# adaLN rows turned in 32x32 blocks by VectorE, one load and several products reordered, and a reshaped last residual in a two-layer inference step

### What does this kernel compute?

```python
for i in range(DEPTH):
    shift, scale, gate = jnp.split(c @ ada_w[i] + ada_b[i], 3, axis=-1)   # adaLN
    h = rmsnorm(x, norm_pre[i]) * (1.0 + scale[:, None, :]) + shift[:, None, :]
    if i < N_A:
        y, S_i, sh_i = rwkv7_time_mix(h, ...)       # 16 heads of 64, state 64x64
    else:
        c_kv, k_pe = shared_kv(x, c, pos, *kv_p)    # has an adaLN of its own
        y = mla_mix(h, pos, keys[0], keys[1], ...)  # 8 heads, latents of 256 + 64
    x = x + gate[:, None, :] * rmsnorm(y, norm_post[i])

# rwkv7_time_mix, each token of each head:
S = S * w_t + (S @ -kk_t) (kk_t * a_t)^T + v_t k_t^T ;  y_t = S @ r_t
# mla_mix:
q, gate = h @ w_in; o_lat = softmax(q_lat . c_kv + q_pe . k_pe) @ c_kv
o = einsum('bthc,chv->bthv', o_lat, w_uv); return (o * silu(gate)) @ w_out
```

### What does the change do?

Six things are changed.

1. The rows of the twelve later groups are moved out of PSUM by VectorE, as a transposition in 32x32 blocks, and no longer by a copy on ScalarE. TensorE then makes four products with `sel` (now 32 columns) as the stationary operand and 36 moving columns each, where it made four with 128 stationary columns of the rows and 9 moving columns.
2. The load of the second late group is issued before eight other loads, x among them, and not behind them. In the last pair the decode factors are turned ahead of the chunk products.
3. The turn of b and k (`turn_bk`) of the next pair goes behind two more tiles of projection.
4. The cache is turned one attention step earlier.
5. The products of the decode tokens' latents (`combine`, and the product with UV) are cut in two, with halves of output tiles between them; the first output tile waits for each head by itself.
6. In the last residual ScalarE multiplies by the gate as it copies the output tile. VectorE's two operations then take two tiles at once in the first part and four in the second, over prompt and decode columns together, and y is stored in six transfers, not eight.

```diff
@@ SyncE
+            sp.wait_ge(s_wu, 1)
+            late_group(1)
             sp.wait_ge(s_yT, PAIRS)
...
             for i in range(1, NADA):
-                sp.wait_ge(s_wu, i)
-                late_group(i)
+                if i > 1:
+                    sp.wait_ge(s_wu, i)
+                    late_group(i)
...
+                w = 2 * (i + 1)
+                for k in range(0, KT, w):
+                    sp.wait_ge(s_res, 2 * KT + (KT // 2 if i else 0) + k // w + 1)
+                    sp.dma_start(o["y"][:, k:k + w, c], R0[:, k:k + w, c]).then_inc(s_y, 16)
@@ ScalarE
-            def ada_rows_between(m):
-                act.wait_ge(s_ada_mm, ADA_FIRST + m + 1)
-                mark(A(adarow, bk[:, 1, :], ACT.Identity), s_adr)
...
-            def ada_rows(i):
-                act.wait_ge(s_wu, i + 1)
-                mark(A(laterow, bk[:, 0, :], ACT.Identity), s_lr)
...
-                mark(A(Y[:, t, c], ps, ACT.Identity), s_oa)
+                x = min(c.stop, T) - c.start
+                last = A(Y[:, t, c.start:c.start + x], ps[:, 0:x], ACT.Identity, scale=A0[:, t, 0:1])
+                if c.stop > T:
+                    mark(last)
+                    last = A(Y[:, t, T:N], ps[:, x:], ACT.Identity)
+                mark(last, s_oa)
@@ TensorE
+            def ada_blocks(out, blocks):
+                for g in range(4):
+                    last = mm(out[g * G32:(g + 1) * G32, 0:9 * ADA_MT], sel[:, :],
+                              blocks.rearrange("p (t g n) -> p g t n", t=ADA_MT, g=4)[:, g, :, 0:9], start=True, stop=True)
+                return last
...
+                if not more:
+                    turn_factors()
                 chunk_products(m, 0)
...
                     norm_sums(m, 1)
-                    turn_bk(m + 1)
                 if m + 2 < PAIRS:
                     project(m + 2, 0, 2, 4)
+                if more:
+                    turn_bk(m + 1)
...
-                if n:
-                    turn_cache(n)
+                if n + 1 < NSTEP:
+                    turn_cache(n + 1)
...
-            part_tile(0, 5)
-            combine()
-            part_tile(0, 6)
+            part_tile(0, 5, 0, 4)
+            combine(0)
+            part_tile(0, 5, 4, KT)
+            part_tile(0, 6, 0, 4)
+            combine(1)
+            part_tile(0, 6, 4, KT)
             pe.wait_ge(s_dvd, 2)
             for h in range(H):
+                if h == H // 2:
+                    part_tile(0, 7, 0, 4)
...
-            part_tile(0, 7)
+            part_tile(0, 7, 4, KT)
@@ VectorE
+            def ada_rows_between(m):
+                dve.wait_ge(s_ada_mm, ADA_FIRST + m + 1)
+                mark(V.transpose(adarow, bk[:, 1, :]), s_adr)
...
+                    if ch == 5:
+                        ada_rows_between(m)
...
             then(V.bn_aggr(bag, bst), s_dd)
+            dve.wait_ge(s_Sst, 32 * PAIRS)
+            ada_rows(0)
             dve.wait_ge(s_dr, 1)
...
-                x = slice(c.start, min(c.stop, T))
-                for k in range(KT):
-                    then(V.tensor_tensor(Y[:, k, x], Y[:, k, x], st[:, x], ALU.mult))
-                    mark(V.scalar_tensor_tensor(R0[:, k, x], Y[:, k, x], A0[:, k, 0:1], R0[:, k, x], ALU.mult, ALU.add), s_res)
+                w = 2 * (i + 1)
+                rs = st[:, c].unsqueeze(1).to_broadcast([P, w, c.stop - c.start])
+                for k in range(0, KT, w):
+                    q = slice(k, k + w)
+                    then(V.tensor_tensor(Y[:, q, c], Y[:, q, c], rs, ALU.mult))
+                    mark(V.tensor_tensor(R0[:, q, c], R0[:, q, c], Y[:, q, c], ALU.add), s_res)
```

More of the change, by code:

```diff
@@ L76 @@
 NUSE = 10
-ARENA = 10060
+ARENA = 10040
 G32 = 32
@@ L268, in build @@
         prow = sb("prow", [P, 1])
-        sel = sb("sel", [P, 9])
+        sel = sb("sel", [P, G32])
         s_const = sem("constants_loaded")
@@ L561, in _ @@
             for i, c in enumerate(PARTS):
[L562 to L565, removed]
+                w = 2 * (i + 1)
+                for k in range(0, KT, w):
+                    sp.wait_ge(s_res, 2 * KT + (KT // 2 if i else 0) + k // w + 1)
+                    sp.dma_start(o["y"][:, k:k + w, c], R0[:, k:k + w, c]).then_inc(s_y, 16)
+            sp.wait_ge(s_y, 16 * (KT // 2 + KT // 4))
             sp.wait_ge(s_Sst, 32 * PAIRS)
@@ L735, in _ @@
                     prep(m + 1, "g")
-                ada_rows_between(m)
                 if more:
@@ L823, in b_in @@
                     mark(A(g, g, ACT.Exp, scale=-1.0), s_ba)
-            ada_rows(0)
             for t in range(SPL):
@@ L838, in _ @@
             first_part(0, 7)
-            ada_rows(1)
             rstd(st[:, HALVES[0]])
@@ L852, in _ @@
             shifted(0, 4, KT)
-            ada_rows(2)
             rstd(st[:, HALVES[1]])
@@ L863, in _ @@
             rstd(st[:, HALVES[1]])
-            ada_rows(3)
             b_in(0, 4)
@@ L949, in _ @@
             row_exp(0)
+            cache_turned(0)
             for n in range(NSTEP):
@@ L958, in _ @@
                 rows_turned(n)
-                cache_turned(n)
+                if n + 1 < NSTEP:
+                    cache_turned(n + 1)
             decode_exp(NS - 1)
+            act.wait_ge(s_a0, 3)
             part_tile(0, 0)
@@ L989, in ada_columns @@
                 for t in range(ADA_MT):
-                    last = mm(out[:, 9 * t:9 * t + 9], rows_[:, t * P:(t + 1) * P], sel[:, :], start=True, stop=True)
+                    last = mm(out[:, 9 * t:9 * t + 9], rows_[:, t * P:(t + 1) * P], sel[:, 0:9], start=True, stop=True)
+                return last
[3 more added lines that the diff above has]
+                              blocks.rearrange("p (t g n) -> p g t n", t=ADA_MT, g=4)[:, g, :, 0:9], start=True, stop=True)
                 return last
@@ L1192, in ada_turn @@
                     pe.wait_ge(s_HYa, PAIRS)
-                ada_columns(out, adarow).then_inc(s_adt, 1)
+                ada_blocks(out, adarow).then_inc(s_adt, 1)
             def inverse_products(m):
@@ L1321, in _ @@
                 else:
-                    turn_factors()
                     early_part(0, 2)
@@ L1410, in ada_turn @@
                 pe.wait_ge(s_adb, ADA_MT * i)
-                ada_columns(bk[:, 1, :], laterow).then_inc(s_lt, 1)
+                ada_blocks(bk[:, 1, :], laterow).then_inc(s_lt, 1)
             def prompt_sum(src, k, last):
@@ L1428, in out_weights, with part_tile @@
                 return w.rearrange("p (k e) -> p k e", k=KT)
-            def part_tile(i, t):
+            def part_tile(i, t, k0=0, k1=KT):
                 u, c = KT * i + t, PARTS[i]
@@ L1435, in part_tile @@
                     pe.wait_ge(s_oa, FT + u - 3)
-                for k in range(KT):
+                for k in range(k0, k1):
+                    if u == 0:
+                        pe.wait_ge(s_pog, k + 1)
                     last = mm(pj[:, u // 2 % 2, u % 2, 0:c.stop - c.start], w[:, k, :], OG[:, k, c],
                               start=(k == 0), stop=(k == KT - 1))
-                last.then_inc(s_om, 1)
+                if k1 == KT:
+                    last.then_inc(s_om, 1)
             def part_sums(i):
@@ L1558, in _ @@
             b_in(0, 4)
+            b_in(0, 5)
             ada_turn(3)
-            for t in range(5, BT):
+            for t in range(6, BT):
                 b_in(0, t)
@@ L1628, in _ @@
             for h in range(H):
-                pe.wait_ge(s_ba, B_K + max(h - 1, 0))
+                pe.wait_ge(s_ba, B_K + h - 1)
                 for a in range(2):
@@ L1739, in turn_combine, with combine @@
                 tr(bk[:, 0, 0:NS], wrow[0:NS, :], ident[0:NS, 0:NS]).then_inc(s_cwt, 1)
-            def combine():
+            def combine(a):
                 pe.wait_ge(s_cws, 1)
[L1743 to L1747, removed]
+                c = slice(a * P, (a + 1) * P)
+                mm(bk[:, 1 + a, 0:NS * H], kvn[0:NS, TT, c], wnd[0:NS], start=True, stop=False)
+                for s in range(NS):
+                    last = mm(bk[:, 1 + a, s * H:(s + 1) * H], o4[:, s, c], wsel[:, s, :], start=False, stop=(s == NS - 1))
                 last.then_inc(s_col, 1)
@@ L1776, in _ @@
             row_values(NSTEP - 1)
-            pe.wait_ge(s_pog, H)
             part_tile(0, 0)
@@ L2159, in _, with ada_rows @@
             finish(PAIRS - 1)
+            def ada_rows(i):
+                dve.wait_ge(s_wu, i + 1)
+                mark(V.transpose(laterow, bk[:, 0, :]), s_lr)
             dve.wait_ge(s_pt, 32)
@@ L2227, in part_residual @@
                 c = PARTS[i]
+                if i == 1:
+                    dve.wait_ge(s_oa, FT + 2 * KT)
+                    yd_ = Y[:, :, T:N]
+                    then(V.tensor_tensor(yd_, yd_, A0[:, :, 1:9], ALU.mult))
                 mean(bk[:, 2 + i, 0:c.stop - c.start], st[:, c], D)
                 dve.wait_ge(s_oa, FT + KT * (i + 1))
[L2230 to L2234, removed]
-                x = slice(c.start, min(c.stop, T))
```

(15 more changed lines are left out.)

### What did one profiled run look like?

The page is one execution under the profiler, slowest core; times in us unless marked ns, Lnnn a source line. Parts: engine busy times, 40 slices in busy tenths (PEclk is TensorE's granted clock), DMA queues, the critical chain, the costliest instruction groups (busy, mean ns, idle before and its releaser), DMA issues.

```text
span 1031.5 us, 23804 instructions
## 1 busy us (share of the span) xinstructions
PE 972.4 (94%) x10413; PEld 707.1 (69%) x10413; DVE 522.4 (51%) x1008; ACT 355.6 (34%) x733; POOL 88.3 (9%) x146
## 2 busy tenths in 40 slices
PE   3788999999999999999999799999999999999996
PEld 1467767777776777777644577887775677776576
DVE  2985455554645556464574543575203555543106
ACT  2233434224243323423321334422323454543102
POOL 0011010111101001110100110000010001000101
PEclk9899999999999999999999999999999999999988
DMA  8602040220404022040442744017342124333002
GB/s 348 289 2 83 2 145 25 86 85 3 168 2 166 5 86 85 13 158 2 185 153 84 289 164 163 1 41 272 143 139 56 74 104 160 148 117 151 1 0 83
DMA packets 20279, 110.38 MB, mean 107 GB/s; under 512 B 7240, under 2 KB 12112, under 8 KB 14032
## 3 DMA queue, kind: packets, MB, share of 16 engines
q1 hardware_dynamic: 14144, 85.18, 22.0%
q0 software_dynamic: 2304, 20.97, 5.6%
q10 hardware_dynamic: 3728, 2.71, 0.9%
HBM read 102.34 MB, written 5.19 MB: 104 GB/s over the span
## 4 chain that ended last, share of the span: by engine, by line
PE 85%; DVE 8%; DMA 2%; ACT 2%; SPq 1%; issue 1%; DVEq 0%; ACTq 0%
PE pj L1055 22%; PE pj L1521 8%; PE pj L1437 6%; PE pj L1620 3%; PE pj L1685 3%; PE pj L1288 3%; PE bk L984 2%; PE bk L1672 2%; PE bk L1164 2%; PE bk L1174 2%; DVE XM L1939 2%; PE bk L1656 2%; PE pj L1704 2%; PE bk L1597 2%; PE bk L1657 2%; PE bk L1119 2%
## 5 line engine op out<-in xcount | busy, mean ns | idle before, releaser
L1055 PE MATMUL pj<-XM,ring 128*128 128x260 f32 x992 | 254.5, 397 | 3.0 <-DVE R L1987 2.1
L1055 PEld LDWEIGHTS pj<-XM,ring 128*128 128x128 f32 x992 | 178.5, 191 | 39.0 <-issue 8.0
L1521 PE MATMUL pj<-R,ring 128*128 128x256 f32 (+1 forms) x352 | 78.3, 384 | 0.0
L1521 PEld LDWEIGHTS pj<-R,ring 128*128 128x128 f32 x352 | 66.6, 190 | 10.9 <-issue 0.9
L686 ACT ACTIVATE arena<-ring 64x256 f32<-64x256 f32 x80 | 33.2, 415 | 79.9 <-DVE ring L2041 78.7
L2049 DVE TENSOR_TENSOR arena<-arena,bk 128x512 f32<-128x512 f32 x40 | 27.5, 688 | 61.9 <-PE bk L1174 61.9
L2020 DVE TENSOR_TENSOR ring<-bk,arena 128x512 f32<-128x512 f32 x32 | 22.1, 689 | 35.2 <-PE bk L1119 34.7
L925 ACT ACTIVATE arena<-bk,arena 128x128 f32<-128x128 f32 (+3 forms) x32 | 16.9, 528 | 51.3 <-DVE arena L2335 51.3
L1164 PEld LDWEIGHTS bk<-arena,ring 64*64 64x64 f32 x1280 | 22.5, 134 | 17.3 <-DVE arena L2049 12.5
L2044 DVE TENSOR_TENSOR arena<-bk,arena 128x512 f32<-128x512 f32 x40 | 27.4, 686 | 11.3 <-PE bk L1164 11.3
L1174 PEld LDWEIGHTS bk<-arena,ring 64*64 64x64 f32 x640 | 22.3, 134 | 15.6 <-issue 15.6
(11 more groups left out here) (376 smaller groups left out, 1799.9 us busy)
## 6 DMA issues: line engine op xcount, KB each, us to landing
ring<-in_ada SPq DMA_DIRECT2D x10, 2048.0 KB, 8.9
ring<-in_w_in SPq DMA_DIRECT2D x8, 2048.0 KB, 7.2
XM<-in_ada SPq DMA_DIRECT2D x6, 2048.0 KB, 13.0
ring<-in_b_w_in SPq DMA_DIRECT2D x3, 2048.0 KB, 7.7
ring<-in_w_out SPq DMA_DIRECT2D x2, 2048.0 KB, 8.3
R<-in_xT SPq DMA_DIRECT2D x2, 1040.0 KB, 6.3
R<-in_xT SPq DMA_DIRECT2D x1, 2080.0 KB, 12.3
XM<-in_Sd SPq DMA_DIRECT2D x1, 2048.0 KB, 14.0
```

The lines of the kernel that those rows point to most:

```text
L1055: last = mm(out, w[:, e, k, :], XM[:, e, k, a * HALF:(a + 1) * HALF], start=(k == 0), stop=(k == KT - 1))
L1521: last = mm(pj[:, v // 2 % 2, v % 2, 0:c.stop - c.start], w[:, k, e * P:(e + 1) * P], H1[:, k, c], start=(k == 0), stop=(k == KT - 1))
```

### How long did it take before?

| what | value |
|---|---|
| time, median of 3 runs | 1034.08 us (1031.53 to 1034.62) |
| profiled execution: its time, its span | 1033.31 us, 1031.5 us |
| busy TensorE / VectorE / ScalarE / GpSimd | 972.4 / 522.4 / 355.6 / 88.3 us |
| chain of waits, by engine | TensorE 85%, VectorE 8%, DMA 2%, ScalarE 2% |
| granted TensorE clock, whole span | 0.982 |
| granted clock 982-984, 984-986, 986-988, 988-992, 992-998, 998-1002 us | 1.00, 0.70, 0.50, 0.54, 1.00, 0.57 |
| TensorE's last instruction ends | 1022.5 us |
| VectorE, last residual (L2232 to L2238) | 1023.61 to 1029.19 us |
| VectorE STREAM_TRANSPOSE of 128x512 (L2041) | 711 ns, mean of 40 |
| VectorE multiply (L2237) of 128x128, of 128x384 | 0.28 us, 0.55 us |

### What happened to the run time?

The kernel now needs 2.5% less time.

The changed kernel takes 1008.6 us (median of 3, 1005.01 to 1008.85) where the kernel before takes 1034.08: ratio 0.9749, 95% interval 0.9727 to 0.9772. The span of the profiled execution falls by 24.4 us, from 1031.5 to 1007.1 us, at a mean granted clock of 0.985 (0.982 before).

The account below looks back on a forecast made before the run. TensorE was taken to bound the kernel, busy 972 of 1031 us. Gains of 5, 4, 2.5, 4, 2.7 and 0.8 us were summed to 19, taken as 16: 1018 us, range 1009 to 1026.

Parts of the forecast that it names:

- Turns: Turning each of twelve adaLN groups on TensorE: 0.95 us falls to an estimated 0.6 us, 4 us in all.
- VectorE pays for it: VectorE's 0.71 us transposition of a group's rows falls in a scan step without other work.
- Turn of b and k: In the pairs: turning b and k later hides about half of the 5.1 us waited for, 2.5 us.
- Load between the layers: Between the layers: earlier load of the second late group ends 8.2 us of loss, about 3 given back, net 5 us.
- The gap of 3 us by VectorE's late row: Between the layers: VectorE turns the first late row only behind its statistics, giving back about 3 us.
- Latents' products: At the end: dense halves between the narrow latent products bring back most of 5 us lost to the clock, 4 us.
- Attention and single waits: The single waits before the output tiles and in attention give 0.8 us.
- Last residual: At the end on VectorE: 5.6 us falls to 2.9 with four operations of about 0.72 us each, 2.7 us gained.
- The cut from 19 to 16 us: Whole kernel: the terms' sum of 19 us was taken as 16, as some may turn into other waits.

### Why the prediction fell short

The kernel gained 25.5 us (1034.08 to 1008.6 us). 16 were forecast, with 1009 us as the lowest time of the range; the sum of the terms had been 19. The direction and most of the places were right; the sizes were not. The largest single cause is the turn of the twelve adaLN groups: done alone in the kernel before it took the time from 1032.57 to 1024.89 us, 7.7 us, and put back into the changed kernel it cost 6.3. The rest is spread over the load, attention, the latents' products, the turn of b and k and the last residual. (What a part is worth is taken from the ratios to the kernel before, which took 1032.4 to 1034.08 us beside the different runs, and not from the bare times; each such figure is uncertain by about 3 us, so that the times alone do not rank the parts. By the profiles the turns' 6.7 us, worked out below, are the largest part, ahead of 4.1 us in attention with the single waits.)

The steps that failed are two terms, the turns (4 us forecast, 6 to 8 measured) and attention with the single waits (0.8 forecast, 4.1 measured), and the cut of 3 us at the end. Terms that came out too large (load, latents, last residual, 3.4 us in all) hid a part of the miss, and a gap of 1.5 us that went was in no term.

Point by point:

- **Turns, forecast 4 us: too small.** The step that failed is the price of the new turn, estimated at 0.6 us for 0.95 from "a quarter of the stationary columns", a gain of 0.35 us. The trace has records of 0.27 us for 0.96, and from pair to pair the list of products gains 0.56 us, both with the turns done alone (59.78 to 59.22 us) and with them put back (59.16 to 58.60): at that rate twelve make 6.7 us. With the turns put back 6.3 us were measured; the 7.7 us of the turns alone hold 1.5 us of a gap, told below, in the two profiles. The estimate had no row for the new form. The four products write four different blocks of 32 output partitions, and their records overlap: eight instructions of 210 ns each lie within 0.27 us, and their loads, of 108 ns each, within 0.16 us. The Trainium skill, page "TensorEngine Tiling (Array Packing)", Overview, gives up to 4 times for a small dimension of at most 32, as the array can work as independent tiles; the records' 3.6 times lie within it. No run puts the four products into one block, so what the four blocks bring is not separated from what the smaller operand brings.
- **VectorE pays for it: right.** Its transposition of 0.72 us in a scan step without other work held nobody up in the pairs; a pair became 1.18 us shorter, 0.56 by its turn and 0.62 by the later turn of b and k.
- **Turn of b and k, forecast 2.5 us: right or somewhat small.** Its waits went from 5.1 to 2.7 us, its wait of 0.4 us being gone in six pairs. A pair is 0.62 us shorter with it whether the turn is wide (59.78 to 59.16 us) or narrow (59.22 to 58.60), 3.7 us in six; it was not run alone.
- **Load between the layers, forecast 5 us net: 2.9 us came, a turn included.** The gap of 3 us by VectorE's late row was forecast and measured at 2.71 us. What the sum left out is the clock behind a gap: in the profiled execution the next 16 products took 6.69 us for 3.7. That is not in every execution. With the row turned early the gap and the low clock were gone from the trace and the stage was 4.3 us shorter, 1.18 us of waiting having moved to the decode tokens' transfer; the time, 1005.42 us, could not be told from the changed kernel's, and 1.5 us were lost in attention, where the low clock lasted longer. The earlier load itself is worth 5.0 us by the time: with it alone put back the kernel took 1013.18 us, and the stage 33.00 us for 29.36.
- **Latents' products, forecast 4 us: 3.3 us came.** One low stretch of two is left, behind the first half, and the two half tiles there take 7.10 us for 5.4. With the products whole again the kernel took 1011.6 us, 4.9 us more. TensorE counts as busy throughout these stretches, so it is the 8-column products, and not standing still, that precede the fall. The Trainium skill, page "TensorE: Matmul & The Clock Gate", "What's actually happening", says that a monitor sets the clock by how busy the array has been recently, and that it has two levels only; the trace shows both levels, 0.50 and 1.00, and a fall while TensorE counts as busy.
- **Attention and single waits, forecast 0.8 us: 4.1 us came**, 3.3 in attention and 0.8 ahead of the keys' projection. The step that failed is the size of this term: the waits that the trace before shows at these places come to 3.6 us, and the profile after has 0.4 of them left.

```profile
PE bk L1656 <- ACT arena L925: 1.6, 1, 1.6
...
PE pj L1631 <- ACT R L906: 0.8, 1, 0.8
PE pj L1437 <- DVE XM L2345: 0.8, 1, 0.8
...
PE pj L1704 <- ACT ring L937: 0.4, 1, 0.4
```

With the cache turned late again the kernel took 1010.31 us, 4.7 us more by the ratios, of which the profile gives about 2.1 us to the order and 1.7 to a longer low clock. The rest of the 3.3 us was not separated; the wait of 0.8 us ahead of the first output tile is among it.
- **Last residual, forecast 2.7 us: 2.1 us came.** VectorE's four operations take 0.73 us each, as estimated, and end 2.9 us after they begin, for 5.6. But the span ends 2.9 us behind the last one, for 2.3 before; the last transfer has twice the tiles.
- **The cut from 19 to 16 us** rested on no row. New waits did come (2.7 us), and they were already in the sum.

About 1.5 us of the first stage come from a gap in the middle of a run of products in the last pair (1.53 us at 521 us, put down to issue) that the profile of before has and none of the other seven. It is absent with the turns alone too, where the decode factors are turned in their old place, so the reordering of these did not remove it; what made it is open. The reordering itself, the turn of b and k, the waits by head and the last residual were not run alone.

### What carries over to other kernels?

Price a small product by its place in the array as well as by its columns: four products to four blocks of 32 output partitions took hardly longer than one (0.27 us for 0.21), so a layout that lets another engine turn 32x32 blocks can take more than half off TensorE's share (0.56 of about 0.8 us a turn here). Count what the next product's start gains, and not how much shorter the records are. Before moving a copy to another engine's ordered list, look at what stands ahead of it there: the copy cost 0.7 us, its place 2.7 us and in some executions the clock. Leave several short runs of narrow products between wide ones rather than one long run, and do not cut a sum of terms without a row for the cut.

### What did the runs show of the hardware?

The clock does not fall the same way in each execution. Behind the same gap of 2.7 us TensorE ran at half clock for nearly 7 us in one profile (574 to 581 us), and at full clock in another: the next 16 products took 6.69, 6.67, 5.15, 5.13, 3.72 and 3.70 us in six profiles. The changed kernel's own times go with the clock: 1005.01 us with a mean granted clock of 0.990, and 1008.85 us with 0.985; at which place the faster execution kept it is not on record. Two profiles of kernels that differ by 2 us are better compared stage by stage, with the clock beside each.
